# The products and sums of 16 modulation parts: from VectorE between attention steps to GpSimd, a whole part at a time

## What was changed

GpSimd takes all 16 parts. It starts when the compressed branch of the NSA attention is done (`c_dv`), waits for a part, multiplies all 8 groups by their broadcast factors in place (128 x 2048 elements), and halves the groups three times: 1024, 512 and 256 elements. The first three instructions each end before the next one starts (`link`). The last one raises `ada_done` by 8. The instructions of VectorE for this are gone from the attention and from the projection. The small constants that GpSimd made at this place now come after the 16 parts.

```diff
-        def modulate_part(dve, m):
-            ch, k = ADA_DVE[m // ND], m % ND
-            if k == 0:
-                arrived(dve, "ada", ch)
-            w, s = chunk("ada", ch)[:, k, :], vecs[:, 80 + k:81 + k]
-            if k == 0:
-                ins = dve.tensor_scalar(ada_sum[ch], w, s, None, ALU.mult)
-            else:
-                dve.wait_ge(ada_done, m)
-                ins = dve.scalar_tensor_tensor(out=ada_sum[ch], in0=w, scalar=s, in1=ada_sum[ch],
-                                               op0=ALU.mult, op1=ALU.add)
-            ins.then_inc(ada_done, 1)
...
+        def modulate_chunk(pool, link, n):
+            ch = ADA_DVE[n]
+            arrived(pool, "ada", ch)
+            w = chunk("ada", ch)
+            link(pool.tensor_tensor(w, w, vecs[:, 80:88].unsqueeze(2).to_broadcast([P, ND, SW]), ALU.mult))
+            link(pool.tensor_tensor(w[:, 0:4, :], w[:, 0:4, :], w[:, 4:8, :], ALU.add))
+            link(pool.tensor_tensor(w[:, 0:2, :], w[:, 0:2, :], w[:, 2:4, :], ALU.add))
+            pool.tensor_tensor(ada_sum[ch], w[:, 0, :], w[:, 1, :], ALU.add).then_inc(ada_done, ND)
+            pool.wait_ge(ada_done, ND * (n + 1))
+            pool.sem_inc(ada_read, 1)
...
-                if beside and m < len(steps):
-                    modulate_part(dve, EARLY_DVE * ND + m)
...
+            pool.wait_ge(silu_ok, 1)
+            pool.wait_ge(c_dv, C_O)
+            for n in range(len(ADA_DVE)):
+                modulate_chunk(pool, link, n)
...
-            dve_attend(dve, link, nsa_steps, True)
-            def some_parts(first):
-                for m in range(first, min(first + PARTS_A_JOB, len(ADA_DVE) * ND)):
-                    modulate_part(dve, m)
-            dve_project(dve, link, moba_jobs,
-                        {j["at"]: lambda n=n: some_parts(EARLY_DVE * ND + O_NSA + PARTS_A_JOB * n) for n, j in enumerate(moba_jobs)})
+            dve_attend(dve, link, nsa_steps)
+            dve_project(dve, link, moba_jobs)
```

More of the change, by code:

```diff
@@ L674, in two_block_layer, with dve_attend @@
         MOD_AFTER = {n: parts for n, parts in MOD_AFTER.items() if parts}
-        def modulate_part(dve, m):
-            ch, k = ADA_DVE[m // ND], m % ND
-            if k == 0:
-                arrived(dve, "ada", ch)
-            w, s = chunk("ada", ch)[:, k, :], vecs[:, 80 + k:81 + k]
-            if k == 0:
-                ins = dve.tensor_scalar(ada_sum[ch], w, s, None, ALU.mult)
-            else:
-                dve.wait_ge(ada_done, m)
-                ins = dve.scalar_tensor_tensor(out=ada_sum[ch], in0=w, scalar=s, in1=ada_sum[ch],
-                                               op0=ALU.mult, op1=ALU.add)
-            ins.then_inc(ada_done, 1)
[L689 to L693, removed]
+        def modulate_chunk(pool, link, n):
[8 more added lines that the diff above has]
+            pool.sem_inc(ada_read, 1)
+        def dve_attend(dve, link, steps):
             def accumulate(st):
```

## What the kernel has to compute

```python
def first_block(x, c, ada_w, ada_b, ...):
    cond = jax.nn.silu(c)                                   # 1024 values
    mod = (cond @ ada_w[l] + ada_b[l])[:, None, :]          # ada_w: 1024 x 6144
    sh1, sc1, g1, sh2, sc2, g2 = jnp.split(mod, 6, axis=-1)
    h = rms_norm(x, ln1_g[l]) * (1.0 + sc1) + sh1
    x = x + g1 * hybrid_mixer(h, ...)     # NSA attention and MoBA attention, 8 heads each, then w_out
    h = rms_norm(x, ln2_g[l]) * (1.0 + sc2) + sh2
    x = x + g2 * sparse_moe(h, ...)       # 32 experts, 4 per token
    return x

def reference(x, c, ada_w, ...):
    x = first_block(x, c, ada_w, ...)
    return second_block(x, ...)           # differential attention and retention
```

## Baseline

| | before |
|---|---|
| time, median of 3 | 1927.72 us |
| profiled execution, its own time | 1927.72 us |
| its span | 1925.5 us |
| TensorE busy | 1812.2 us (94%) |
| VectorE busy | 689.3 us (36%) |
| ScalarE busy | 341.7 us (18%) |
| GpSimd busy | 139.5 us (7%) |

### Its profile

One profiled execution on the slowest core, in us unless ns is written; L12 is line 12 of the kernel. 1 busy time (PEld: TensorE's weight loads), 2 busy tenths in 40 slices (PEclk: granted clock), 3 DMA queues, 4 the chain that ended last, 5 costly groups with the idle time before them and its releaser, 6 DMA issues.

```text
span 1925.5 us, 32017 instructions
## 1 busy us (share of the span) xinstructions
PE 1812.2 (94%) x13240; PEld 847.5 (44%) x13240; DVE 689.3 (36%) x1742; ACT 341.7 (18%) x733; POOL 139.5 (7%) x208
## 2 busy tenths in 40 slices
PE   5999999997999999999999989999999899989989
PEld 2466746744433333333333323333333274656754
DVE  3369956504322222222231313231313143385240
ACT  3126611612000000000000001000000022261010
POOL 1020000000011110101111101011010100000000
PEclk9999999999899999999999999999999999999999
DMA  9722321422699999999999999999999792100001
GB/s 319 238 85 79 109 89 44 176 93 93 242 378 397 395 403 404 404 395 395 402 403 403 401 400 402 403 392 387 405 401 414 291 289 67 43 1 1 1 0 44
DMA packets 133401, 495.23 MB, mean 257 GB/s; under 512 B 22587, under 2 KB 72677, under 8 KB 84104
## 3 DMA queue, kind: packets, MB, share of 16 engines
q1 hardware_dynamic: 116624, 466.91, 62.3%
q0 software_dynamic: 11264, 19.27, 4.2%
q10 hardware_dynamic: 5368, 7.00, 1.0%
HBM read 481.08 MB, written 17.43 MB: 259 GB/s over the span
## 4 chain that ended last, share of the span: by engine, by line
PE 68%; DMA 21%; DVE 6%; SPq 2%; issue 2%; ACT 1%; ACTq 0%; POOL 0%; DVEq 0%; POOLq 0%
PE bank L1526 20%; DMA ring<-in_exp_w_dram 19%; PE bank L434 10%; PE bank L1549 10%; PE bank L447 8%; PE bank L855 6%; PE bank L636 2%; SPq L956 1%; PE bank L614 1%; PE bank L625 1%; DVE arena L717 1%; PE bank L409 1%; DVE arena L802 1%; PE bank L1514 1%; DMA arena<-in_x_dram 1%
## 5 line engine op out<-in xcount | busy, mean ns | idle before, releaser
L1526 PE MATMUL bank<-ring,arena 128*32 128x512 f32 x5568 | 637.7, 599 | 28.6 <-DMA ring<-in_exp_w_dram 20.4
L1526 PEld LDWEIGHTS bank<-ring,arena 128*32 128x32 f32 x5568 | 170.6, 110 | 380.2 <-issue 330.8
L1549 PE MATMUL bank<-ring,arena 128*32 128x512 f32 (+1 forms) x3392 | 309.9, 519 | 14.8 <-DMA ring<-in_exp_w_dram 13.4
L1549 PEld LDWEIGHTS bank<-ring,arena 128*32 128x32 f32 x3392 | 109.8, 110 | 218.1 <-issue 172.6
L434 PE MATMUL bank<-hT,ring 128*128 128x512 f32 x448 | 203.6, 605 | 2.0 <-ACT hT L838 1.1
L1969 DVE COPY arena<-bank 128x8 f32<-128x8 f32 (+1 forms) x32 | 5.3, 165 | 364.3 <-PE bank L1499 354.4
L1248 ACT ACTIVATE arena<-bank 128x384 f32<-128x384 f32 (+2 forms) x64 | 29.5, 461 | 574.3 <-PE bank L1514 574.2
L434 PEld LDWEIGHTS bank<-hT,ring 128*128 128x128 f32 x448 | 85.1, 193 | 103.0 <-issue 101.0
L447 PE MATMUL bank<-ring,hT 128*128 128x256 f32 (+1 forms) x640 | 128.2, 360 | 0.0
L1983 DVE TENSOR_TENSOR arena<-bank,arena 128x512 f32<-128x512 f32 x87 | 54.9, 684 | 188.2 <-PE bank L1526 188.2
L447 PEld LDWEIGHTS bank<-ring,hT 128*128 128x128 f32 x640 | 111.4, 190 | 15.2 <-issue 2.4
(11 more groups left out here) (374 smaller groups left out, 1584.8 us busy)
## 6 DMA issues: line engine op xcount, KB each, us to landing
ring<-in_exp_w_dram SPq DMA_DIRECT2D x384, 1024.0 KB, 27.0
ring<-in_ada_w_dram SPq DMA_DIRECT2D x24, 1024.0 KB, 14.4
ring<-in_w_in_dram SPq DMA_DIRECT2D x23, 1024.0 KB, 9.5
ring<-in_w_out_dram SPq DMA_DIRECT2D x8, 1024.0 KB, 7.6
arena<-in_x_dram ACTq DMA_DIRECT2D x1, 2048.0 KB, 17.4
ring<-in_w_in_dram SPq DMA_DIRECT2D x8, 256.0 KB, 6.4
expert_sums<-arena POOLq DMA_DIRECT2D x4, 512.0 KB, 4.2
h_rows<-arena ACTq DMA_DIRECT2D x4, 512.0 KB, 3.3
```

The costliest lines, as they stand in the source:

```text
L1526: mm = pe.matmul(bank[g][QUAD * c:QUAD * (c + 1), :].rearrange("p (h n) -> p h n", h=2), rowsT[:, k, QUAD * g:QUAD * (g + 1)], w[:, :, SW ...
L1549: mm = pe.matmul(bank[b][QUAD * c:QUAD * (c + 1), 0:width], rowsT[:, g, 2 * q + j, :], w[:, col:col + width], start=(q == 0 and j == 0), s ...
```

## Measured

New time over old: 1.0189, so slower.

The changed kernel takes 1964.02 us (median of 4 runs, 1962.33 to 1967.44) against 1928.35 us for the kernel before (median of 4 runs too): a ratio of 1.0189, with a 95% interval of 1.0175 to 1.0204. It is slower by 36 us.

The account below looks back on a forecast made before the run. The prediction took TensorE and VectorE to bound the NSA attention, with VectorE's steps held by GpSimd: 157 us against 91.00, so 66 us more, passed on to the later stages. It predicted 1992 us, 1955 to 2015.

Parts of the forecast that it names:

- such an instruction waits for the end of GpSimd's running one: NSA attention: L700, VectorE's instruction with two SBUF inputs in each step, was expected to wait until GpSimd's running instruction ends.
- three to four steps pass per part: NSA attention: with four GpSimd instructions a part, three to four steps fit into one part of 9.1 us.
- 8 are left over: NSA attention: 56 of 64 steps pass beside GpSimd's 16 parts in 146 us; 8 more follow at 1.37 us.
- the attention becomes 157 us: NSA attention: 146 us beside 16 parts and 8 more steps make 157 us against 91.00, so 66 us more.
- The length of a part: GpSimd beside the NSA attention: an estimated 2.4 ns an element, so 3840 elements make 9.1 us a part.
- The steps in a part: NSA attention: three to four steps a part, 56 of 64 beside the parts, 8 more at 1.37 us.
- The number of parts: NSA attention: all 16 parts of GpSimd priced as running beside it, 146 us.
- the projection gains nothing and has its sums in time: MoBA projection: no gain, TensorE being busy for 102.09 of 102.70 us; it finds all sums ready and starts late.
- taking the work from VectorE is worth some 3 us: NSA attention: 0.48 us off every VectorE step brings hardly more than MoBA's pace, 1.37 us a step, some 3 us.
- strongest way to the other side: NSA attention: tiny L700 not held, GpSimd done by about 295 us, 3 to 5 us kept: 1923 us; faster 0.10.

## Review

### Why the prediction was right in kind and too high by 28 us

**The main cause.** It is the gate product of the NSA attention, one element a lane with two SBUF inputs. Beside GpSimd's long instructions it took 1104 ns on average instead of 159, 64 times: 60.5 us of waiting (64 x 945 ns) in a chain that TensorE and ScalarE depend on. On the chain of work that ended last this product has 47.2% of the stage. Not all of the waiting lengthened the stage, since VectorE has some 20 us to spare in it when nothing is held (busy for 64.27 of 85.30 us). With that one product written with a single SBUF tensor input the attention fell from 127.70 to 85.30 us and the kernel from 1964.02 to 1920.23 us, while GpSimd did the same work.

**That such an instruction waits for the end of GpSimd's running one: right.** The prediction took this from an early stretch in which the two engines slow one another, and named this instruction. In the trace 42 of the 64 were held, and each of them ended within 0.02 us of the end of a GpSimd instruction. The Trainium skill, "SBUF — State Buffer", section "Who interferes with whom", says that two SBUF inputs contend with a GpSimd instruction that reads SBUF, and that whoever starts first keeps the port for the whole instruction; the trace agrees, with 2965 ns for the longest of these products beside a GpSimd product of 3.6 us.

**That three to four steps pass per part: right. That 8 are left over: luck.** Four passed in 8.44 us. At four a part all 64 steps stand beside 16 parts, and none is left over. The prediction had 8 left because it counted three and a half steps a part; the trace has 8 left because only 14 parts ran beside the attention.

**That the attention becomes 157 us: wrong, and this is the step that failed.** It stood as 16 parts of 9.1 us and 8 steps more. Measured were 14 parts of 8.44 us (118.2 us) and 9.4 us for the last 8 steps, 127.6 us. Three terms make up the 29 us between them:

- The length of a part, 16 x 0.66 = 10.6 us: the estimate doubled a one-input select, 2.4 ns an element. The sums did cost about that (2352 ns for 1024 elements, 2.3 each), but the product with a broadcast factor only 1.76 (3613 ns for 2048).
- The steps in a part, 11.0 us: 8 steps of 1.37 us were added behind the parts, and at four steps a part nothing stands there.
- The number of parts, 7.5 us (an estimate: 2 x 8.44 less 9.4): two parts came too late to stand beside the attention, and the last 8 steps ran without them. GpSimd waited 30.1 us for their weights, because a chunk of the projection held the slot. The prediction priced all 16 without following the slots, though in the kernel before these weights, too, are loaded only 15 us after the attention.

All three lay on the same side. The sum itself was 1994 us (1928 and 66); the 1992 stated has no working for the other 2 us.

The Trainium skill, "GPSIMD Engine Reference", section "3.1 Elementwise — side-by-side cycle accounting", gives 4497 ns for a sum of 2048 elements; no run here has that sum, and the broadcast product of that length took 3613. The sums here, 736 ns for 256 and 2352 ns for 1024 elements, rise by 2.1 ns an element, which would make 4.5 us of it, an estimate that agrees.

**That the projection gains nothing and has its sums in time: right.** It took 101.00 us instead of 102.70. The two late parts ended at about 317.7 us, and TensorE waited for neither of their sums.

**That taking the work from VectorE is worth some 3 us: right in kind.** With the waiting gone the attention takes 85.30 instead of 91.00 us, 5.7 us less, a pace of 1.33 us a step; TensorE is then busy for 84.43 of them. VectorE was relieved of 30 us, and the rest was not on the path. With the one-input product the kernel took 1920.23 us, and with GpSimd in pieces of 512 elements 1922.49 us, against 1928.00. The prediction's strongest way to the other side, that the product is not held, had 1923 us: the sum came close, and only its condition was not met.

### What to carry to other kernels

Before moving work to GpSimd, look in the chain beside it for VectorE instructions with two SBUF inputs, however small: each may wait for a whole GpSimd instruction. If it is as small as the one here, give it one SBUF tensor input (one of 512 elements with one input was held for up to 1.74 us), or keep GpSimd's instructions short; here either turned a loss of 36 us into a gain of 5 to 8. And follow the buffers before pricing an overlap: only 14 of the 16 parts could run where all were expected to.

### What the runs showed of the hardware that was not expected

A scalar read from SBUF does not count as a second input. The one-input product still reads the gate from SBUF as its scalar for each lane, and it took 212 to 216 ns in all 64 cases with GpSimd at work beside it. It is the dearer form where nothing is held: 214 against 159 ns.

With two SBUF tensor inputs the size of the waiting instruction does not matter: one element a lane was held as 512 were. With one it does. In the projection of the changed kernel, where two parts of GpSimd ran, VectorE's groups were these (mean over 8, only two of them beside these parts):

```profile
L505 DVE TENSOR_TENSOR arena<-arena 128x512 f32<-128x512 f32 x8 | 8.2, 1021 | 47.1 <-ACT arena L539 47.1
...
L508 DVE TENSOR_TENSOR arena<-arena 128x512 f32<-128x512 f32 x8 | 6.9, 864 | 0.3
...
L506 DVE SCALAR_TENSOR_TENSOR arena<-bank,arena 128x512 f32<-128x512 f32 x8 | 5.5, 691 | 0.3
L507 DVE TENSOR_SCALAR arena<-arena 128x512 f32<-128x512 f32 x8 | 5.0, 622 | 0.3
```

Before they took, in this order, 692, 693, 691 and 427 ns. The two with two SBUF inputs were held, for up to 2.81 us (L505), and so was L507, a `tensor_scalar` of 512 elements with one SBUF tensor and two constants, for up to 1.74 us; L506, with an input in PSUM, was not. The gate product in its one-input form is a `tensor_scalar` too, of one element, and was never held. From which size on it is held, no run here shows.

GpSimd is held in turn, here by less: beside the projection its sum of 512 elements took up to 1.60 us in the kernel with the one-input product, against 1.27 to 1.28 us beside the attention. One such sum started 0.27 us after a 128x512 product of VectorE with two SBUF inputs (L505).
